# Down projection of the shared expert: all eight output groups behind the loop over the experts

## The edit

No group of the shared down projection runs between experts any more; all eight run behind the loop, in banks that rotate. As they may now use the first bank as well, TensorE waits there for the last copy out of it (`hb_ready`). VectorE's program follows from the same list: its loop is no longer cut, and it adds all eight groups to `x` behind the loop, before the first `combine`.

```diff
-SHARED_AFTER = (3, 6, 9, 11, 13)
+SHARED_AFTER = ()
 ...
                 for i in range(6):
                     slot_count[i] += 16 * NE * 3 // RING
                 pe.wait_ge(s["y_done"], hi)
+                pe.wait_ge(s["hb_ready"], hi + 1)
                 pe.sem_inc(s["gate_done"], 2)
                 pe.sem_inc(s["th_done"], 1)
                 pe.sem_inc(s["y_done"], 1)
```

## The computation

```python
def moe_ffn(h, router_w, router_bias, w_gate, w_up, w_down, ws_gate, ws_up, ws_down):
    ...
    hid = jax.nn.silu(jnp.einsum('td,edf->tef', t, w_gate)) * jnp.einsum('td,edf->tef', t, w_up)
    hid = hid * gates.astype(hid.dtype)[..., None]
    routed = jnp.einsum('tef,efd->td', hid, w_down)
    shared = (jax.nn.silu(t @ ws_gate) * (t @ ws_up)) @ ws_down
    return (routed + shared).reshape(B, S, D)

def run_trunk(...):
    ...
    for l in range(DEPTH):                       # DEPTH = 2
        ...
        x = x + g2[:, None, :] * moe_ffn(h, ...) # D = 1024, expert width 512
```

## Baseline

| | before |
|---|---|
| device time, median of 3 runs | 1696.29 us (1695.8 to 1696.33) |
| the profiled execution's own time | 1697.38 us |
| its span in the profile | 1695.8 us |
| TensorE matmuls, busy | 1574.8 us (93%) |
| VectorE busy | 470.9 us (28%) |
| ScalarE busy | 310.1 us (18%) |
| HBM traffic over the span | 225 GB/s |
| granted TensorE clock, mean | 0.958 |

### One profiled run, no edit

The page is one execution under the profiler, slowest core; times in us unless marked ns, Lnnn a source line. Parts: engine busy times, 40 slices in busy tenths (PEclk is TensorE's granted clock), DMA queues, the critical chain, the costliest instruction groups (busy, mean ns, idle before and its releaser), DMA issues.

```text
span 1695.8 us, 30546 instructions
## 1 busy us (share of the span) xinstructions
PE 1574.8 (93%) x12491; PEld 1176.6 (69%) x12491; DVE 470.9 (28%) x1218; ACT 310.1 (18%) x606; POOL 209.2 (12%) x305
## 2 busy tenths in 40 slices
PE   6999999999989999999975989998989999999975
PEld 4777868768657877777654866555868777777754
DVE  2413234042264101011115545554133011101125
ACT  2111020110133011111103413222041111111113
POOL 0200000000010311111112131000102111111130
PEclk9999999999999999999996989999989999999986
DMA  9938266483495399799975131001741789999941
GB/s 356 379 127 279 100 211 220 148 292 135 162 371 195 105 370 359 271 363 384 390 246 207 47 111 46 8 25 54 294 150 51 259 306 343 361 328 384 385 163 68
DMA packets 209687, 383.94 MB, mean 226 GB/s; under 512 B 31023, under 2 KB 78053, under 8 KB 209454
## 3 DMA queue, kind: packets, MB, share of 16 engines
q1 hardware_dynamic: 161492, 325.36, 53.2%
q0 software_dynamic: 35392, 40.28, 7.3%
q10 hardware_dynamic: 12698, 16.75, 2.9%
HBM read 349.36 MB, written 32.77 MB: 225 GB/s over the span
## 4 chain that ended last, share of the span: by engine, by line
PE 83%; DVE 7%; DMA 7%; ACT 2%; issue 1%; POOL 0%; DVEq 0%; SPq 0%; POOLq 0%; ACTq 0%
PE PS L454 77%; DMA wring<-moe_w_up 3%; PE PS L788 2%; PE PS L802 1%; DMA y_rows<-arena 1%; DVE xT L1792 1%; DVE hT L1486 1%; DVE rs L1483 1%; DMA arena<-y_rows,didx 1%; PE PS L498 1%; DVE wring L1865 1%; DMA arena<-x_sample 1%; PE PS L1067 1%; DVE arena L1773 1%; DMA wring<-mla_w_o 0%
## 5 line engine op out<-in xcount | busy, mean ns | idle before, releaser
L454 PE MATMUL PS<-wring,arena 128*64 128x128 f32 (+4 forms) x5648 | 421.8, 312 | 11.7 <-DMA wring<-moe_w_up 8.2
L454 PE MATMUL PS<-hT,wring 128*128 128x260 f32 (+2 forms) x1696 | 371.0, 385 | 13.0 <-ACT hT L1185 10.0
L454 PEld LDWEIGHTS PS<-wring,arena 128*64 128x64 f32 (+2 forms) x5648 | 304.2, 135 | 112.1 <-issue 87.9
L454 PEld LDWEIGHTS PS<-hT,wring 128*128 128x128 f32 (+1 forms) x1696 | 314.5, 190 | 66.6 <-issue 17.0
L1135 ACT ACTIVATE arena<-PS 128x512 f32<-128x512 f32 (+4 forms) x132 | 86.6, 659 | 574.2 <-PE PS L454 416.4
L454 PE MATMUL PS<-arena 128*64 128x128 f32 (+7 forms) x1296 | 160.9, 342 | 2.8 <-DVE arena L1579 1.3
L454 PEld LDWEIGHTS PS<-arena 128*64 128x64 f32 (+2 forms) x1296 | 113.3, 161 | 50.0 <-issue 35.6
L1749 DVE TENSOR_TENSOR arena<-arena,PS 128x128 f32<-128x128 f32 x92 | 26.5, 289 | 361.0 <-PE PS L454 361.0
L454 PE MATMUL PS<-arena,wring 128*128 128x260 f32 (+1 forms) x448 | 96.8, 397 | 0.7 <-DVE arena L1833 0.7
L454 PEld LDWEIGHTS PS<-arena,wring 128*128 128x128 f32 (+1 forms) x448 | 78.4, 187 | 17.7 <-issue 5.2
L1265 ACT ACTIVATE arena<-PS 128x128 f32<-128x128 f32 x92 | 25.5, 278 | 252.5 <-PE PS L454 252.5
(11 more groups left out here) (278 smaller groups left out, 1393.4 us busy)
## 6 DMA issues: line engine op xcount, KB each, us to landing
wring<-w_ada SPq DMA_DIRECT2D x24, 2048.0 KB, 13.5
wring<-moe_w_gate SPq DMA_DIRECT2D x24, 2048.0 KB, 16.1
wring<-moe_w_up SPq DMA_DIRECT2D x24, 2048.0 KB, 19.8
wring<-moe_w_down SPq DMA_DIRECT2D x24, 2048.0 KB, 17.2
wring<-ret_w_in SPq DMA_DIRECT2D x16, 1024.0 KB, 8.1
y_rows<-arena POOLq DMA_DIRECT2D x62, 256.0 KB, 12.2
wring<-state_ret SPq DMA_DIRECT2D x8, 1024.0 KB, 11.9
out_state_s<-wring ACTq DMA_DIRECT2D x8, 1024.0 KB, 11.0
```

The source lines that it names most:

```text
L454: return pe.matmul(out, lhsT=lhsT, rhs=rhs, start=start, stop=stop)
```

## Measured

Change in run time: +0.46%.

| | before | after |
|---|---|---|
| device time, median | 1695.77 us (1692.64 to 1696.33) | 1702.76 us (1700.07 to 1704.46) |
| span of the profiled execution | 1695.8 us | 1700.6 us |
| ratio, 95% interval | | 1.0046 (1.0033 to 1.0058) |

Each median is of six runs. By the ratio the kernel became slower by 0.46%, 7.8 us (5.6 to 9.8); the medians themselves lie 7.0 us apart. The two profiled executions lie 4.8 us apart in span, so the traces show about three fifths of the loss; the rest stays within the 4.4 us by which executions of the changed kernel differ. The measured time lies in the forecast's range (1692 to 1705), but above its 1699.0, and the likeliest outcome that it named was no change.

What follows compares the result with a forecast made beforehand. TensorE sets the loops' pace until the weights do. Losing 21.8 us behind the loops less 20.5 us back inside gives +1.3; 1.4 us more for the clock gives 1699.0 us, range 1692.0 to 1705.0.

Steps and rivals of the forecast that it cites:

- the likeliest outcome that it named: Whole kernel: practically the same time as before, chance 0.44, against 0.16 for faster and 0.40 for slower.
- the first loop ends on its weights: First layer's loop: it ends on a weight load, 24.69 us of the chain, so not all 19.3 us come back.
- the second would come to meet them: Second layer's loop: without its groups it meets the weights too, so 13 of 19.3 us come back.
- the eight groups behind the loop no longer hide under the store and the gather: Behind the loops: eight groups take about 28.2 us, against 19.3 and 16.4 us until the first combination starts before the change.
- what the first loop gives back: First layer's loop: only the two groups ahead of the full-rate stretch let loads start sooner, 7.5 us back.
- lower clock near the loops' ends: Near the loop's end: longer waits for weights let TensorE's clock sag, adding 1.4 us.
- 21.8 us were forecast: Behind the loops: combination 9.9 us later in the first layer, everything behind it 11.9 us later in the second.
- The rival that the forecast named as the strongest: Both loops: weights hold them earlier, only 4 and 9 us come back, time 1705 us; chance of slower 0.40.

## Afterwards

### Why the prediction was partly right and where it missed

**Main cause.** The change is slower (0.46%, 7.8 us) because five groups per layer went from a place where they were largely free to one where they are largely paid for. Inside the loops TensorE is held by the expert weights for a good part of the time: with half of the bytes left out of seven in eight of their loads in both kernels, the changed one was 17.3 us faster than the other, with all of them it is 7.8 us slower. With full loads the loops gave back 2.2 us and 11.9 us of the 19.3 us of groups that each had lost, and the stretches behind them grew by 8.75 and 11.2 us. The first layer carries the loss: with the groups moved there alone the kernel was 4.9 us slower (2.4 to 7.5), in the second layer alone the time was unchanged (ratio 0.9989 to 1.001).

**The mechanism held.** The forecast said that the first loop ends on its weights, that the second would come to meet them, and that the eight groups behind the loop no longer hide under the store and the gather. All three show in the trace after the change.

**The step that failed: what the first loop gives back.** It took the two groups ahead of the stretch with the highest transfer rates (those behind experts 3 and 6) as returned, 7.5 us; one came back, 3.5 us at the last load of weights, and 2.2 us were left at the loop's end. The issue times of the loads, at which SyncE hands them to the DMA queue, show why. The loads before the change (start, length of the issue, instruction; the ring's places lie in several tiles):

```profile
710.58 0.39 SPq L2101 DMA_DIRECT2D wring<-moe_w_down  x1
...
729.45 7.46 SPq L2101 DMA_DIRECT2D shape_tables_sb<-moe_w_up  x1
...
749.74 0.37 SPq L2101 DMA_DIRECT2D arena<-moe_w_down  x1
...
838.44 9.31 SPq L2101 DMA_DIRECT2D wring<-moe_w_up  x1
```

and the same loads after it:

```profile
705.44 0.39 SPq L2102 DMA_DIRECT2D wring<-moe_w_down  x1
...
724.37 7.99 SPq L2102 DMA_DIRECT2D shape_tables_sb<-moe_w_up  x1
...
740.75 0.37 SPq L2102 DMA_DIRECT2D arena<-moe_w_down  x1
...
833.65 8.59 SPq L2102 DMA_DIRECT2D wring<-moe_w_up  x1
```

The first load is issued 5.1 us sooner: 1.27 us because the loop itself began sooner, and 3.86 for the group behind expert 3. The third is 9.0 us sooner, as the group behind expert 6 is gone, too. But the last, the `up` load that the loop's end waits for, is only 4.8 us sooner: from the third to the last it takes 92.9 us where it took 88.7. What the second group had given was lost again. That group had run from about 729 to 732.5 us, while an issue took 7.46 us (at 729.45, where others take 0.4 us) and the transfers ran at 378 to 402 GB/s (windows of 5 us from 725 to 740); its going only closed a gap in the transfers behind it. That gap before the change, and the matching time after it, in the columns of the windows (the last number is GB/s):

```profile
745.00:756.00 11.00, 11.00 (x142) 8.09 (x138) 1.16 (x4) 1.34 (x4) 2.04 (x3) 1.00 0.89 312
```

```profile
740.00:751.00 11.00, 11.00 (x140) 8.02 (x138) 1.02 (x4) 1.75 (x4) 2.04 (x3) 1.00 1.05 388
```

From the first load to the last it is 127.86 us before and 128.21 after, with three groups (behind experts 6, 9 and 11) gone from between; the group behind expert 13 had run behind the last issue, during the wait for that load. With half of the bytes left out, first load and last stand so without the change:

```profile
707.71 0.39 SPq L2103 DMA_DIRECT2D wring<-moe_w_down  x1
...
819.96 0.39 SPq L2103 DMA_DIRECT2D wring<-moe_w_up  x1
```

and so with it:

```profile
702.43 0.39 SPq L2104 DMA_DIRECT2D wring<-moe_w_down  x1
...
803.12 0.39 SPq L2104 DMA_DIRECT2D wring<-moe_w_up  x1
```

There the distance shrinks from 112.25 to 100.69 us, by 11.56, the whole time of the same three groups. So with full loads it is the weights' bytes that set this distance, and the three groups in it were free.

Counted from the loop's start, the last load is issued 3.5 us sooner, one group's time but 0.35 us; behind it the loop took 1.3 us longer. The forecast had read the start of the held stretch from slices of transfer rate 42.4 us long (384 GB/s from 763 us on); the slice of 363 GB/s ahead of them, in which the group behind expert 6 ran, had little more than that one gap to give. No run moved the group behind expert 6 alone.

**The clock.** For lower clock near the loops' ends the forecast had 1.4 us in all. The windows show 2.1 us in the second loop. In the first the matmuls that stayed took 5.65 us longer, but between the first load and the last this was hardly lost, as that distance grew by 0.35 us only: slower matmuls there mostly shorten the next wait. It counts behind the last weights. TensorE's timeline behind the last weights of the first loop, before the change (idle time before in brackets):

```profile
863.18 3.59 PE L454 MATMUL PS<-wring,arena 128*64 128x128 f32 x32 [4.08 <-DMA wring<-moe_w_up]
866.60 1.92 PE L454 MATMUL PS<-arena 128*64 128x128 f32 x32
```

and after it, with the granted clock (the number behind the brackets) of two of the pieces in the table of windows:

```profile
858.30 3.68 PE L454 MATMUL PS<-wring,arena 128*64 128x128 f32 x32 [3.97 <-DMA wring<-moe_w_up]
861.77 3.12 PE L454 MATMUL PS<-arena 128*64 128x128 f32 x32
...
865.08 1.97 PE L454 MATMUL PS<-wring,arena 128*64 128x128 f32 x32
```

```profile
858.30:861.98 3.68, 3.68 (x34) 3.68 (x36) 0.00 (x0) 0.00 (x0) 0.00 (x0) 0.50 0.31 117
865.08:867.05 1.97, 1.97 (x34) 1.80 (x34) 0.29 (x1) 0.14 (x1) 0.00 (x0) 1.00 0.00 0
```

After 4 us of waiting for weights 32 matmuls take 3.68 us at a granted clock of 0.50, 1.2 GHz, and later 1.97 us at 1.00, 2.4 GHz. Before the change the second 32 were back at speed (1.92 us); after it they were not (3.12), though the last gap was as long. This cannot be put down to the change, as the first loop without it shows the same in another execution, that of the kernel with the groups moved in the second layer alone:

```profile
861.98 3.68 PE L454 MATMUL PS<-wring,arena 128*64 128x128 f32 x32 [4.05 <-DMA wring<-moe_w_up]
865.45 3.08 PE L454 MATMUL PS<-arena 128*64 128x128 f32 x32
```

With the groups moved in the first layer alone the second 32 took 2.06 us. What decides how long the lower clock lasts was not tried. A wait for weights can so cost more than its own length, where no further wait stands behind it. The Trainium skill, "TensorE: Matmul & The Clock Gate", section "Loop structure matters more than you think", says that a long wait for DMA between matmuls drops the clock to half; by that rule, the trace agrees, with 0.50 behind the wait.

**The second loop.** 13 us were forecast to come back, 11.9 came, the rest of 19.3 having gone into a new wait on the last `up` weights (24 us in the chain), with 5.3 us more of idle TensorE in the loop, and into 2.1 us of lower clock.

**Behind the loops.** 21.8 us were forecast, 19.95 measured (8.75 and 11.2). Eight groups took 28.3 us, as expected. The 1.9 us too many are in the step from the first combination to the first addition to `x`: it took 2.5 us in the first layer (902.25 to 904.79) and 3.0 in the second (1654.28 to 1657.25), where 3.8 had been carried over from before, because the second combination runs straight behind the first once both gathers have long landed.

Added up from the traces, 19.95 lost behind the loops less 14.15 given back in them is 5.8 us, and 1.0 us less elsewhere makes the 4.8 us between the spans; the forecast had 21.8 less 19.1. So the loops gave back 4.95 us less than forecast, while the stretches behind them cost 1.85 us less and the rest of the kernel took 1.0 us less. These errors set each other off in part, so it is in part luck that the time came as near to the forecast as it did. The range's ends, 1692 and 1705, also leave out the 1.4 us for the clock that its middle holds. The rival that the forecast named as the strongest, both loops held earlier than thought with 4 and 9 us back, came nearer in the sum (13 us, where 14.15 came). The 3 us between the spans' 4.8 and the timed 7.8 are not explained by one pair of traces. In a later series the kernel before took 1697.41 us (median of 19), 5.4 us below the changed kernel's 1702.76, so the six runs that it was timed by may lie low; this is not shown.

**What was free.** Moving only the group behind expert 3 to the stretch behind the loop made the kernel 5.8 us faster (3.6 to 8.0): it lay ahead of the stretch held by the weights, and a fourth group behind the loop still fits under the store and gather. Moving only the one behind expert 13 could not be told from no change (ratio 0.9981 to 1.0013). In the trace of that kernel the second loop gave back 4 us for it all the same; that execution was 6 us faster than the kernel's median, and what the others lose stays open.

### What to carry to other kernels

Filler work between steps of a loop that streams weights had a price here only where the stream did not hold the loop. To find the held stretch, do not go by coarse slices of transfer rate; take the distance between the issues of the same two loads in two versions, and see whether it shrinks with the work taken out (here 127.86 and 128.21 us with all bytes, 112.25 and 100.69 with half of them left out). Long issues alone do not mark its start: two of about 5 us stand at 614.72 and 619.93 us in the kernel before, ahead of the group that did come back. Behind the loop, count how much fits under the latency that already stands there, here four groups of eight (five to seven were not tried), and put only that much there. When a change lengthens waits of TensorE, add the slower matmuls behind the last of them to the sum.

### What the runs showed of the hardware

The expert weights and the units' rows together held 391 GB/s over 27 us on the core that ran alone. In the window of the kernel before (last two numbers: DMA share and GB/s):

```profile
1572.00:1599.00 27.00, 27.00 (x318) 20.34 (x316) 3.02 (x11) 3.11 (x8) 3.92 (x6) 1.00 1.05 391
```

The Trainium skill, "DMA: Bandwidth & Descriptors", section "Where 436 GB/s comes from", sets the HBM side of such transfers at about 358 GB/s per core, half of what its stack has for two; here, with one core of the chip running, the measurement lies above it, and it decides for a core that runs alone.

Twice the idle time in the first loop (10.36 to 21.77 us) came with 5.65 us more in the matmuls that stayed, half as much again as the waits themselves added. With the lighter loads, where the loops' idle time stayed under 3 us, the granted clock of the loops was 1.00.
